# A state-space group's opening steps issued within the last attention head of a decoder layer on eight cores

**Trace summary.** The page is one execution under the profiler, slowest core; times in us unless marked ns, Lnnn a source line. Parts: engine busy times, 40 slices in busy tenths (PEclk is TensorE's granted clock), DMA queues, the critical chain, the costliest instruction groups (busy, mean ns, idle before and its releaser), DMA issues.

```text
span 3288.2 us, 55575 instructions; the slowest of 8 cores (3261.6 to 3288.2 us)
## 1 busy us (share of the span) xinstructions
PE 2646.9 (80%) x15072; PEld 1369.2 (42%) x15072; DVE 2026.5 (62%) x4034; ACT 1629.9 (50%) x3396; POOL 1389.4 (42%) x2632
## 2 busy tenths in 40 slices
PE   1687777678884988899968777776888769799999
PEld 1334444345451433444433344343454434344444
DVE  0257767667761567677731667675767535787774
ACT  2256777566661344444421577775655613444441
POOL 4222232257663555554211222222665635555521
PEclk8799999789996999999979998988988889999999
DMA  7502121322207379666633000002222153987773
GB/s 149 109 10 38 27 33 15 42 34 36 39 8 147 129 147 154 144 139 141 139 93 78 14 8 14 8 2 39 37 33 36 27 160 116 170 144 142 141 141 84
DMA packets 83804, 260.23 MB, mean 79 GB/s; under 512 B 9000, under 2 KB 17320, under 8 KB 81712
## 3 DMA queue, kind: packets, MB, share of 16 engines
q0 software_dynamic: 58720, 167.86, 31.9%
q1 hardware_dynamic: 24784, 88.82, 7.7%
HBM read 389.87 MB, written 33.57 MB: 129 GB/s over the span
## 4 chain that ended last, share of the span: by engine, by line
PE 47%; DVE 14%; issue 12%; ACT 11%; DMA 8%; POOL 6%; POOLq 1%; DVEq 0%; ACTq 0%; SPq 0%; another core or an unknown queue 0%
PE ps L115 44%; DMA wup<-w_up 3%; DMA rowd<-x 3%; DVE xT L136 2%; PE ps L118 2%; DMA rowd<-bgate 2%; ACT lnv L121 2%; ACT PT L121 2%; ACT rs L121 1%; DVE rowb L124 1%; DVE av L136 1%; DVE qf L140 1%; DVE ytok L136 1%; ACT junk L121 1%; DVE ag L136 1%
## 5 line engine op out<-in xcount | busy, mean ns | idle before, releaser
L115 PE MATMUL ps<-hT,wup 128*128 128x512 bf16 x2816 | 646.1, 390 | 66.8 <-DMA wup<-w_up 41.5
L115 PEld LDWEIGHTS ps<-hT,wup 128*128 128x128 bf16 x2816 | 280.5, 100 | 422.0 <-issue 112.6
L121 ACT ACTIVATE PT<-ps 128x512 bf16<-128x512 f32 (+3 forms) x640 | 307.8, 526 | 154.3 <-PE ps L115 152.1
L115 PE MATMUL ps<-wdn,actT 128*128 128x512 bf16 x1408 | 314.7, 381 | 0.4 <-DVE actT L124 0.3
L136 DVE SCALAR_TENSOR_TENSOR ag<-ps,pfm_sb,ag 128x511 f32<-128x511 f32 x352 | 263.5, 749 | 76.4 <-ACT ag L121 43.6
L124 POOL TENSOR_TENSOR sq<-qf 128x512 bf16<-128x512 f32 x128 | 135.4, 1058 | 371.1 <-DVE qf L140 367.7
L136 DVE SCALAR_TENSOR_TENSOR av<-ps,pfm_sb,av 128x511 f32<-128x511 f32 x352 | 263.5, 748 | 39.1 <-ACT av L121 6.0
L124 POOL TENSOR_TENSOR rowa<-rowa,rowb 128x512 f32<-128x512 f32 x128 | 162.5, 1270 | 259.5 <-DVE rowb L124 257.6
L115 PE MATMUL ps<-hT,wqk 128*128 128x512 bf16 x1024 | 256.8, 397 | 4.7 <-ACT lnv L121 2.7
L115 PE MATMUL ps<-qT,kT 128*128 128x512 bf16 (+3 forms) x640 | 211.6, 373 | 46.3 <-DVE qf L140 16.3
L115 PE MATMUL ps<-vtok,PT 128*128 128x129 bf16 x2176 | 203.6, 238 | 27.3 <-POOL PT L155 18.0
(11 more groups left out here) (189 smaller groups left out, 5263.9 us busy)
## 6 DMA issues: line engine op xcount, KB each, us to landing
wup<-w_up POOLq DMA_DIRECT2D x176, 512.0 KB, 7.0
wx<-w_xbc POOLq DMA_DIRECT2D x96, 256.0 KB, 3.9
rowd<-x SPq DMA_DIRECT2D x32, 512.0 KB, 4.8
rowa<-x SPq DMA_DIRECT2D x32, 512.0 KB, 3.6
x_scr<-rowa SPq DMA_DIRECT2D x32, 512.0 KB, 2.6
rowa<-x_scr SPq DMA_DIRECT2D x32, 512.0 KB, 6.3
y<-rowa SPq DMA_DIRECT2D x32, 512.0 KB, 2.9
wdn<-w_down POOLq DMA_DIRECT2D x44, 256.0 KB, 15.2
```

What stands on the lines that cost most here:

```text
L115: return NO_INST if self.h is None else self.h.matmul(out, lhsT=lhsT, rhs=rhs, start=start, stop=stop)
L121: return NO_INST if self.h is None else self.h.activation(out=out, in_=in_, func=func, **kw)
```

**Old kernel.**

| what | value |
|---|---|
| median of 3 runs | 3302.38 us (3283.74 to 3399.99) |
| profiled execution, its own time | 3289.75 us |
| span of its slowest core (core 4) | 3288.2 us |
| spans of all cores | 3261.6 to 3288.2 us |
| mean granted TensorE clock, core 4 | 0.914 |
| busy on core 4: TensorE, VectorE, ScalarE, GpSimd | 2646.9, 2026.5, 1629.9, 1389.4 us |
| chain that ended last, by engine | PE 47%, DVE 14%, issue 12%, ACT 11%, DMA 8%, POOL 6% |

**Computes.**

```python
def hybrid_token_mixer(h, ...):
    proj = h @ w_in
    q, k, v, z, xbc, dt = jnp.split(proj, [o1, o2, o3, o4, o5], axis=-1)
    ...
    y_attn = rms_norm(moba_attention(q, k, v), attn_norm_g)      # 8 heads of 128, blocks of 256, top 3
    xbc = jax.nn.silu(causal_dwconv(xbc, conv_ssm_w, conv_ssm_b))  # width 4
    xs, bm, cm = jnp.split(xbc, [D_SSM, D_SSM + SSM_GROUPS * SSM_STATE], axis=-1)
    dt = jax.nn.softplus((dt + dt_bias).astype(jnp.float32))
    a = -jnp.exp(a_log.astype(jnp.float32))
    y = ssd_chunked(xs * dt[..., None], dt * a, bm, cm)          # cumulative sums of dt * a, B and C
    y = (y + xs * d_skip[:, None]).reshape(bsz, seq, D_SSM) * jax.nn.silu(z)
    y_ssm = rms_norm(y per group, ssm_norm_g)
    return jnp.concatenate([y_attn, y_ssm], axis=-1) @ w_out

x = x + gate1 * hybrid_token_mixer(...)
x = x + gate2 * conv_ffn(...)      # gates and shifts: silu(c) @ w_ada + b_ada ("ada")
```

**Patch.** The steps `dt`, `cum`, `acs` 0, the projections and SiLUs of tiles 8 to 11 (B and C) of the first 512 tokens, `btr` 0, `cb` 0 and `cb` 1 leave `ssd_order` and become fifteen side groups of the last head (`ssd_start`), spread over its 40 score tiles. `dt` and `cum` are split so that no engine's step holds another's answer to itself. They take their accumulation banks from attention's ring of four instead of the SSD stage's ring of five. The SSD buffers are laid out anew so that what these steps write lies over attention buffers that the last head has no use for; `ssd_room` is the wait for that. The ada pieces move to the first four heads, two in each. The ring of B and C work tiles goes from three to four. The remaining SSD steps are the same, moved into step functions.

```diff
@@ -202,7 +202,7 @@
     yield from proj_units(0)
     late, n = [], 0
     for h in range(8):
-        side = proj_units(h + 1) if h + 1 < 8 else []
+        side = [[u] for u in proj_units(h + 1)] if h + 1 < 8 else [[("ssd", 7, u) for u in us] for us in ssd_start(b)]
         units, taken = len(side), 0
         n0 = n
         for j in range(4):
@@ -215,17 +215,27 @@
                         yield late.pop(0)[1]
                     if n == n0 + 8:
                         yield ("gate2", h)
-                    while side and taken * 30 < (n - n0) * units:
-                        yield side.pop(0)
+                    if n == n0 + 20 and b == 0 and h < 4:
+                        yield ("ada", 2 * h)
+                    while side and taken * (38 if h == 7 else 30) < (n - n0) * units:
+                        yield from side.pop(0)
                         taken += 1
                 late.append((n + 2, ("pv", h, j, si)))
             late += [(n + 3, ("fin", h, j)), (n + 6, ("yt", h, j))]
             late.sort(key=lambda d: d[0])
-        yield from side
+        for us in side:
+            yield from us
         if h == 7:
             yield from (d[1] for d in late)
-        if b == 0:
-            yield ("ada", h)
+        if b == 0 and h < 4:
+            yield ("ada", 2 * h + 1)
+
+
+def ssd_start(b):
+
+    pj = [[("pj", 0, cc)] for cc in (8, 9, 10, 11)]
+    return [[("dt",)], [("dt2",)], pj[0], [("dt3",)], pj[1], [("cum",), ("cum2",), ("cum3",)], pj[2], [("cum4",)], pj[3],
+            [("cum5",)], [("acs", 0)], [("sil", 0, cc) for cc in (8, 9, 10, 11)], [("btr", 0)], [("cb", 0)], [("cb", 1)]]
 
 
 TILES = (8, 9, 10, 11, 0, 1, 2, 3, 4, 5, 6, 7)
@@ -234,19 +244,6 @@
 def ssd_order(b):
 
 
-    yield ("dt",)
-    for cc in (8, 9, 10):
-        yield ("pj", 0, cc)
-    yield ("cum",)
-    for cc in (8, 9):
-        yield ("sil", 0, cc)
-    yield ("pj", 0, 11)
-    for cc in (10, 11):
-        yield ("sil", 0, cc)
-    yield ("acs", 0)
-    yield ("btr", 0)
-    yield ("cb", 0)
-    yield ("cb", 1)
     for k in range(4, 12):
         yield ("pj", 0, TILES[k])
@@ -465,14 +462,17 @@
     wq = Shelf(agv_at, END).ring("wqk", 2, [128, 8, 2, 128], BF16)
     sh = Shelf(agv_at + 8192, w_at)
     vtok = sh.put("vtok", [128, 16, 8, 129], BF16)
+    room_at = sh.at
     wa2 = sh.ring("wa2", 1, [128, 8, 512], BF16)
-    grow = sh.put("grow", [NSEQ, 512])
     qf = sh.ring("qf", 3, [128, 512])
     lnv = sh.put("lnv", [128, 512])
     rs = sh.put("rs", [128, 512])
     sq = sh.ring("sq", 3, [128, 512], BF16)
-    qT = sh.ring("qT", 2, [128, S], BF16)
-    kT = sh.ring("kT", 2, [128, S], BF16)
+    qT = sh.ring("qT", 1, [128, S], BF16)
+    kT = sh.ring("kT", 1, [128, S], BF16)
+    room_end = sh.at
+    qT.append(sh.put("qT_odd", [128, S], BF16))
+    kT.append(sh.put("kT_odd", [128, S], BF16))
     ytok = sh.ring("ytok", 2, [128, 4, 128], BF16)
     junk4 = sh.put("junk4", [128, 4, 128], BF16)
     gattn = sh.put("gattn", [128, 1024])
@@ -482,18 +482,25 @@
     top8 = sh.put("top8", [128, 8, 8])
     kmf = sh.put("kmf", [128, 8])
     kmb = sh.put("kmb", [128, 8], BF16)
+    grow = sh.put("grow", [NSEQ, 512])
     NPT = 10
     sh = Shelf(wup_at, wup_at + 16384)
     PT = sh.ring("PT", NPT, [128, 512], BF16)
     acc = sh.ring("acc", 2, [128, 4, 129])
 
     XS = 13
-    sh = Shelf(mix.at, w_at)
-    xT = sh.ring("xT", XS, [128, 512])
-    bcf = sh.ring("bcf", 3, [128, 512])
-    BT = sh.ring("BT", 2, [128, 2, 512], BF16)
-    CTt = sh.ring("CT", 2, [128, 2, 512], BF16)
-    Btok = sh.ring("Btok", 2, [128, 2, 4, 128], BF16)
+    sh = Shelf(mix.at, agv_at)
+    xT = sh.ring("xT", 8, [128, 512])
+    sh = Shelf(agv_at, room_at)
+    bcf = sh.ring("bcf", 4, [128, 512])
+    xT += sh.ring("xTn", XS - 8, [128, 512])
+    odd = [sh.put(n, s, BF16) for n, s in (("BT1", [128, 2, 512]), ("CT1", [128, 2, 512]), ("Btok1", [128, 2, 4, 128]))]
+    dec = sh.ring("dec", 2, [128, 8, 128], BF16)
+    MT = sh.ring("MT", 2, [128, 8, 128], BF16)
+    xdt = sh.ring("xdt", 2, [128, 512], BF16)
+    xdtt = sh.ring("xdtt", 2, [128, 512], BF16)
+    sz = sh.ring("sz", 2, [128, 512])
+    sh = Shelf(room_at, room_end)
     dtr = sh.put("dtr", [128, 16, 16])
     dtl = sh.put("dtl", [128, 16, 16])
     dt_tok = sh.put("dt_tok", [128, 16, 16])
@@ -508,20 +515,19 @@
     corr = sh.put("corr", [128, 12, 3])
     cor1 = sh.put("cor1", [128, 12, 2])
     cor2 = sh.put("cor2", [128, 12, 1])
-    dec = sh.ring("dec", 2, [128, 8, 128], BF16)
-    MT = sh.ring("MT", 2, [128, 8, 128], BF16)
+    BT = [sh.put("BT0", [128, 2, 512], BF16), odd[0]]
+    CTt = [sh.put("CT0", [128, 2, 512], BF16), odd[1]]
+    Btok = [sh.put("Btok0", [128, 2, 4, 128], BF16), odd[2]]
     cbs = sh.ring("cbs", 2, [128, 2, 128], BF16)
-    xdt = sh.ring("xdt", 2, [128, 512], BF16)
-    xdtt = sh.ring("xdtt", 2, [128, 512], BF16)
-    sz = sh.ring("sz", 2, [128, 512])
+    sh = Shelf(room_end, w_at)
     t1 = sh.ring("t1", 2, [128, 512])
     yg = sh.ring("yg", 2, [128, 512])
     yn = [sh.ring("yn%d_" % i, 2, [128, 512], BF16) for i in range(2)]
     junk_s = sh.put("junks", [128, 512], BF16)
-    hin = sh.put("hin", [128, 1024])
     hinb = sh.put("hinb", [128, 1024], BF16)
     ssq_s = sh.put("ssqs", [128, 2, 2])
     rst_s = sh.put("rsts", [128, 2, 2])
+    hin = sh.put("hin", [128, 1024])
 
 
     PS = Banks(nc, {"A": [0, 1, 2, 3], "S": [0, 1, 2, 3, 4], "Y": [5, 6, 7], "O": [4, 5, 6, 7],
@@ -618,6 +624,12 @@
         for k in range(8):
             i = e.mm(u.t[:], w(k), hT[:, k, g * 512:(g + 1) * 512], k == 0, k == 7)
         i.then_inc(*u.filled)
+
+    def ssd_room(e, b):
+
+        e.wait_ge(*qk_done.at(b, 7, 1, 3))
+        e.wait_ge(*PS.of("gate2", b, 6).full)
+        e.wait_ge(*PS.of("s1", b, 6, 3, 15).full)
...
+            elif kind == "ssd":
+                ssd_room(e, b)
+                pe_ssd_step(e, b, s[2], "A")
...
+    def pe_ssd_step(e, b, s, ring):
+        kind = s[0]
+        if kind == "dt":
+            u = PS.take(ring, "dt", b)
+            e.wait_ge(*u.empty)
+            e.wait_ge(*d_wdt[0].at(b))
+            for tt in range(16):
+                for k in range(8):
+                    i = e.mm(u.t[:, tt * 16:(tt + 1) * 16], hT[:, k, tt * 128:(tt + 1) * 128], wdt[:, k, :],
+                             k == 0, k == 7)
+            i.then_inc(*u.filled)
+        elif kind == "cum":
+            for name, tri in (("cum", T0), ("tot", ones_f)):
+                u = PS.take(ring, name, b)
+                e.wait_ge(*dt_v.at("da", b))
+                e.wait_ge(*u.empty)
+                e.mm(u.t[:, 0:256], tri[:], da[:, :, 0:16], True, True).then_inc(*u.filled)
+        elif kind == "acs":
+            g = s[1]
+            u = PS.take(ring, "acs", b, g)
...
+    def act_ssd_step(e, b, s):
         oc, _ = _PF["cw"]
         ob, _ = _PF["cb"]
+        kind = s[0]
+        if kind == "dt2":
+            e.wait_ge(*dt_v.at("abs", b))
+            e.act(dtl[:], dtl[:], AF.Exp, scale=-1.0).then_inc(*dt_a.tick("e", b))
+            e.wait_ge(*dt_a.at("e", b))
+            e.act(dtl[:], dtl[:], AF.Ln, bias=oneT[:, 0:1]).then_inc(*dt_a.tick("ln", b))
+        elif kind == "cum2":
+            u1, u2 = PS.of("cum", b), PS.of("tot", b)
+            e.wait_ge(*u1.full)
+            e.act(ecum[:].rearrange("p a b -> p (a b)"), u1.t[:, 0:256], AF.Exp).then_inc(*dt_a.tick("ecum", b))
+            e.wait_ge(*u2.full)
+            e.act(cdec[:].rearrange("p a b -> p (a b)"), u2.t[:, 0:256], AF.Exp).then_inc(*dt_a.tick("cdec", b))
+        elif kind == "cum4":
+            e.wait_ge(*PS.of("tot", b).out)
+            e.act(dtx[:], dtx[:], AF.Exp).then_inc(*dt_a.tick("dtx", b))
+        elif kind == "pj":
+            g, cc = s[1:]
+            u = PS.of("pj", b, g, cc)
+            e.wait_ge(*u.full)
+            if g:
+                e.wait_ge(*corr_set.at(b, g, cc))
+            if g < 3:
+                e.act(halo[:, cc, :], u.t[:, 509:512], AF.Copy)
+            if cc < 8:
+                m = g * 8 + cc - XS
+                if m >= 0:
+                    e.wait_ge(*PS.of("y", b, m // 8 * 4 + 3, m % 8 // 4).full)
+                a = xT[(g * 8 + cc) % XS]
+            else:
+                a = bcf[(g * 4 + cc - 8) % 4]
+                q = g * 4 + cc - 8 - 4
+                if q >= 0:
+                    e.wait_ge(*cv_sil.at(b, q // 4, 8 + q % 4))
+            e.act(a[:], u.t[:], AF.Identity, scale=pfm[:, oc + cc * 4 + 3:oc + cc * 4 + 4],
+                  bias=pfm[:, ob + cc:ob + cc + 1]).then_inc(*cv_acc.tick(b, g, cc))
...
+    def dve_ssd_step(e, b, s):
+        oc, _ = _PF["cw"]
+        kind = s[0]
+        if kind == "dt":
+            u = PS.of("dt", b)
+            e.wait_ge(*u.full)
+            e.tt(dtr[:], u.t[:, 0:256].rearrange("p (a b) -> p a b", b=16),
+                 pbc[:, 0:16].unsqueeze(1).to_broadcast([128, 16, 16]), ALU.add).then_inc(*u.drained)
+            e.wait_ge(*u.out)
```

(147 more changed lines are left out.)

543 lines of the change are left out of this document (179 added, 364 removed).

**Effect.** Slower: a run takes 0.96% more time than it did.

The changed kernel is slower by about 1%: the ratio to the kernel before is 1.0096, with a 95% interval of 1.0064 to 1.0128 (20 executions of each, medians 3331.05 and 3315.73 us; some executions, whatever the kernel, run several per cent longer at a lower granted clock, and the ratios here and below leave those out). On the kernel before at some 3290 us this is 32 us more. In the profiled execution the slowest core took 3335.6 us, at a mean granted clock of 0.902.

The account below looks back on a forecast made before the run. The prediction took a chain through all engines, none running at full, to bound the kernel where the change acts: 52 us leave, the last heads grow by 2 x 13.5, net 25 us faster, 3268 us, range 3236 to 3304.

Parts of the forecast that it names:

- What leaves the path: Between attention's last work and the first x tile at ScalarE: 29 us leave the first sequence, 23 the second, together 52.
- What the last head grows by: Last head of attention: grows by 12 to 15 us, since ScalarE's 12 us at its 80% share make 15.
- less than half of the added work: Last head: the part of about 15 us VectorE, 12 us ScalarE and 17 us TensorE said to find gaps.
- slow case: Last head: bank held over 3 us, SiLUs delaying exponentials; fifteen side groups at 2.2 us, 66 us against 52, 3315 us.
- The ada pieces: Ada pieces: they keep their work and give nothing either way beyond the gate store leaving the first sequence's path.
- The tables: ScalarE in the last head: two table loads of 1.28 us each, because SiLU comes between exponentials.

**Why the prediction was wrong.**

The prediction said: 52 us leave the path, the last heads grow by 12 to 15 us each, the ada pieces give nothing either way, net 25 us faster (3268 us, within 3236 to 3304). Measured: 1.0096 times the kernel before (1.0064 to 1.0128), slower by 32 us, about 3322. Here the last head is the stretch from its block means to attention's last exponential, the opening that from there to the first copy of the SSD state; both are means over the eight cores.

**What leaves the path: right.** Forecast 29 and 23 us for the two sequences, measured 28.2 (an opening of 92.0 became one of 63.8) and 23.0 (86.8 became 63.8).

**What the last head grows by: the step that failed.** The prediction saw that the head was three quarters busy, took ScalarE's 12 us at an 80% share and made 13.5 us of it, with "less than half of the added work" in gaps. The work itself it had nearly right: 15 us forecast for VectorE and 16.2 measured, 12 and 12.1 for ScalarE, 17 and 21.5 for TensorE, whose clock was lower (core 0, second sequence). But the heads grew from 38.6 and 37.4 us to 74.5 and 74.3, by 35.9 and 36.9 us, nearly three times the forecast: one engine's share was priced, and what was paid is most of the three engines' shares one after another. (The 52 us that the prediction read as the head without side work hold some 17 us of the seventh head's end; the last head itself was 37.9 us there. The busy shares come out alike, 81% of it for ScalarE.)

The main cause of the slowdown is that the four B and C projections were spread over the head one by one. A lone projection is a relay of 6 to 7 us: 1.9 to 3.6 us of TensorE, 0.8 of ScalarE, 2.5 of VectorE, with VectorE and ScalarE mostly waiting for the step before, since every engine's list holds its step at about the same place and what stands behind it must wait even when its data are ready (a reciprocal waited 6.4 us behind the taps). At the opening of the SSD stage the same tiles overlapped one another: nine taps of three of them ran in 7.2 us without a break. So the steps that took 14.4 and 15.3 us there cost 27.5 and 26.4 us in the head. With the four projections put in one row within the same head, nothing left out and the small steps shifted by up to three groups, the heads fell by 12.5 and 13.3 us and the kernel came to 1.0013 (1.0002 to 1.0024) times the time of before. That is 27 of the 32 us by the ratios, 25 by the stages.

The row does not save the forecast, though. With it the heads still grew by 23.4 and 23.6 us (to 62.0 and 61.0) where 13.5 was forecast, and the row's own steps cost them 15.0 and 13.1 us, as much as they had cost at the opening. The kernel missed the forecast by 57 us; the spreading is 26 of them, some 20 are that the work found next to no room even in a row, and 9.4 are the ada pieces.

The relay's members were tried one at a time. A bank of its own for the projections left the heads at 71.6 and 73.5 us of 74.5 and 74.3; so the bank that a tile holds, which the prediction named in its slow case, was not the cause. Putting ScalarE's, VectorE's and GpSimd's steps a group later than the matmuls, bank included, left 69.4 and 74.0 us; where a step stands in the lists is not enough either, as long as each tile goes alone. Leaving out seven matmuls of eight took 6.6 us off TensorE's busy time (10 us of matmuls, less what the rest lost to a lower clock; core 0, second sequence) and 6.7 us off the head; leaving out two taps of three (6.8 us of VectorE) took 9.1 to 9.5 us off it, or 6.2 beside the one core of the changed kernel that had the same clock, 0.78: neither share was hidden, and busy shares of 70 to 80% were no measure of room.

**The clock: left out.** TensorE's granted clock in the last head was 0.91 and 0.86 in the two sequences before (core 0; 0.86 to 0.94 over the cores in the second) and 0.72 and 0.73 after. Of the four spread projections in the second sequence two ran at about 450 ns a matmul (the 1.2 GHz level), in a stretch where TensorE kept waiting for other engines, one at 236 ns and one at 305 ns; in a row all ran at 221 ns (2.4 GHz). The clock is a part of the loss, and not the larger one. In the first sequence one core of the changed kernel was granted 0.78 where the others had 0.72, and its last head took 71.2 us and not 75.0. And the kernel with the other engines' steps a group later had the same granted clock as the one with the projections in a row, 0.80 and 0.75 in the two sequences, with TensorE busy 45.4 and 48.0 us against 45.8 and 46.5, and took 69.4 and 74.1 us against 62.0 and 61.5 (core 0). So of what the row gave back, about 7 us in the first sequence and 12 in the second are not the clock's.

**The sums: no gain, no loss.** The time steps and sums alone cost the two heads 8.4 + 10.5 us and relieved the openings by 13.8 + 7.7, some 5 us of the 13.8 being the gate store and the last ada piece.

**The ada pieces: wrong.** The forecast of "nothing either way" met 9.4 us more in heads one to seven of the first sequence. Before, a head with one piece took 51.3 us, and so did one with none, so that single pieces had been free; with two pieces in each of four heads, the first five stretches from one head's block means to the next took 2.4, 3.3, 0.5, 1.7 and 1.7 us more (mean over the cores). Put back to one a head, two in the seventh, 7.3 us returned in those heads; the whole kernel's time did not resolve it (1.010, 1.0071 to 1.0129). Why the first two heads lose most is open.

**The slow case: the right size for another reason.** It priced each of the fifteen groups at 2.2 us, for a bank held too long and for SiLUs between exponentials; they cost 2.4 (36 / 15). The bank was not it, and that the size fits is luck. The four SiLUs with their two table loads held ScalarE for 4.8 us (2280.11 to 2284.90 us below), once a head; no run moved them alone.

**The tables.** The two table loads of ScalarE were sized right at 1.28 us each, as the timeline of the changed kernel shows:

```profile
2279.51 0.58 ACT L121 ACTIVATE PT<-ps 128x512 bf16<-128x512 f32 x1
2280.11 1.28 ACT L121 ACT_TABLE_LOAD   x1
2281.40 1.15 ACT L121 ACTIVATE BT<-bcf 128x512 bf16<-128x512 f32 x2
2282.46 1.13 ACT L121 ACTIVATE CT<-bcf 128x512 bf16<-128x512 f32 x2
2283.61 1.28 ACT L121 ACT_TABLE_LOAD   x1
2284.90 1.08 ACT L121 ACTIVATE PT<-ps 128x512 bf16<-128x512 f32 x2
```

The Trainium skill, "ScalarE: Activation LUTs", section "What ACT_TABLE_LOAD costs", gives 1283 ns for the load and about 1380 ns more for a drain, 2.66 us a switch. The load agrees; the drain doesn't show here, as the exponential ends at 2280.09 us and the SiLU starts at 2281.40, and by the measurement a switch costs 1.3 us.

**What the parts add up to.** Openings -51.2, sums in the heads +18.9, projections and their steps in the heads +53.9, ada pieces +9.4: +31.0 us.

**What to carry to other kernels.**

Work that crosses several in-order engines is cheaper when several pieces of it stand in a row, so that one tile's steps on one engine run under the next tile's on another, and dear when it is scattered one by one through a stage that already relays between the same engines: here 27.5 and 26.4 us against 15.0 and 13.1 for four tiles and their steps. Even the row only broke even with the place that the work came from. Before moving a step into "room", price it at the length of its whole relay and not at one engine's busy time over its share, and look at what stands behind it in each engine's list. If several tiles must move, move them as one row.

**What the runs showed of the hardware.**

Leaving matmuls out made the clock fall further: with 28 of the 32 left out in the last head, its granted clock on cores 4 to 7 was 0.69 in the first sequence and 0.62 to 0.66 in the second, against 0.72 and 0.72 to 0.73 with all of them. The remaining work was slower, so that 10 us of removed matmuls took 6.6 us off TensorE's busy time (core 0, second sequence). Leaving out two of three taps, with every matmul in place, made it rise to 0.78 and 0.76. The Trainium skill, "TensorE: Matmul & The Clock Gate", section "What's actually happening", describes a clock that is halved by default and released by activity. The projections' matmul times of this case, up to 452 ns scattered and 221 ns in a row, a factor of two, agree with its two levels.
